# The first sixteen modulation columns of a two-model kernel computed on TensorE

## The edit

The sixteen columns are computed as matmuls. The host puts the weights in their natural layout: first_mods[k] holds the rows 128k to 128k+127 of w_mod[0] and its first 2048 columns. A 128x2x8 table of the two conditions is loaded, put through SiLU on ScalarE into a stationary operand padded with zeros to 32 columns a chunk, and for each of eight chunks k TensorE does four matmuls of 512 columns, each into another group of 32 output partitions of one bank, accumulating over k. VectorE copies the bank to SBUF, TensorE transposes it in four pieces of 128x128, and VectorE adds the bias into the modulation table. The tokens are requested first on ScalarE's queue, at the start; the norm's matmuls stand behind those of k = 6; two streamed weight tiles are requested among the weights' blocks. The products on GpSimd and sums on ScalarE are gone, and the SiLU of the broadcast conditions, which the later modulation tiles of block 0 read, stands behind the second step of the first projection. mod_done now counts from the seventeenth tile on.

```diff
@@ -255,14 +255,17 @@
         late = {n: sem(f"{n}_loaded") for n in ("dft", "small_w", "rope2", "context2", "sgu")}
         w_landed = [sem(f"w_landed{i}") for i in range(RAW)]
         m_landed = [sem(f"m_landed{i}") for i in range(MOD_RING)]
-        m_first = [sem(f"first_modulation_landed{i}") for i in range(4)]
+        m_first = [sem(f"first_modulation_landed{k}") for k in range(KD)]
+        columns_landed, identity_landed = sem("condition_columns_landed"), sem("identity_landed")
+        columns_ready = sem("condition_columns_ready")
+        first_rows, first_turned = sem("first_modulation_rows"), sem("first_modulation_turned")
+        first_summed = sem("first_modulation_summed")
         hi_ready = sem("w_hi_ready")
         lo_ready = sem("w_lo_ready")
         tile_done = sem("tile_done")
         drained = [sem("drained_even"), sem("drained_odd")]
         mod_done = sem("mod_done")
         mod_half = sem("mod_context_done")
-        pooled_first, summed_first = sem("first_products"), sem("first_sums")
         cond_landed = sem("conditions_landed")
         mod_drained = sem("mod_drained")
         silu_ready = sem("silu_ready")
@@ -315,10 +318,13 @@
                                           "mix_lo", "sv_sq", "sv_sum", "ws_r", "gated", "g_ready", "prod", "f_hi", "f_lo", "sv",
                                           "lam"]}
 
-        def mod_first(m):
-
-            return (cbuf[:, m * 1024:(m + 1) * 1024] if m < 12
-                    else l_f[:, (m - 12) * 1024:(m - 11) * 1024])
+        def mod_first(k):
+
+            return cbuf[:, k * 2048:(k + 1) * 2048] if k < 6 else l_f[:, (k - 6) * 2048:(k - 5) * 2048]
+
+        c_raw = h_f[:, 256:272].rearrange("p (k v) -> p k v", k=KD)
+        c_cols = h_f[:, 0:256].rearrange("p (k m) -> p k m", k=KD)
+        mod_rows = h_f[:, 512:1024]
 
 
         def mla_plan(layer):
@@ -467,7 +473,7 @@
 
             def m_step(m, shift=0):
 
-                sp.wait_ge(mod_done, shift + (m + 1))
+                sp.wait_ge(mod_done, shift + (m + 1 - MOD_GROUP))
                 m_load(shift + (m + MOD_RING), m % MOD_RING)
 
             def m_steps(m0, count):
@@ -475,17 +481,22 @@
                     m_step(m)
 
 
+            sp.dma_start(c_raw, a["condition_columns"]).then_inc(columns_landed, 16)
+            for k in range(KD):
+                for half in range(2):
+                    sp.dma_start(mod_first(k)[:, 1024 * half:1024 * half + 1024],
+                                 a["first_mods"][k][:, 1024 * half:1024 * half + 1024])\
+                      .then_inc(m_first[k], 16)
+                if k == 0:
+                    sp.dma_start(ident[:, :], a["identity"]).then_inc(identity_landed, 16)
+                if k == 4:
+                    for n in range(2):
+                        w_load(n, n)
+            for n in range(2, RAW):
+                w_load(n, n)
+            for name, dst in (("pair_swap", swap), ("half_ones", halves), ("channel_dft", chan_dft)):
+                sp.dma_start(dst[:, :], a[name]).then_inc(loaded, 16)
             sp.dma_start(cvec[:, :], a["conditions"][0]).then_inc(cond_landed, 16)
-            for m in range(MOD_GROUP):
-                if m % 4 == 0 and m >= 8:
-                    sp.wait_ge(m_first[m // 4 - 2], 16 * 4)
-                sp.dma_start(mod_first(m), mods[m]).then_inc(m_first[m // 4], 16)
-            sp.wait_ge(m_first[2], 16 * 4)
-            for name, dst in (("identity", ident), ("pair_swap", swap), ("half_ones", halves),
-                              ("channel_dft", chan_dft)):
-                sp.dma_start(dst[:, :], a[name]).then_inc(loaded, 16)
-            for n in range(RAW):
-                w_load(n, n)
             for m in range(MOD_RING):
                 m_load(MOD_GROUP + m, m)
             sp.dma_start(rope[:, 0:NX], a["rope1"]).then_inc(loaded, 16)
@@ -529,7 +540,7 @@
                 m0 += QUARTERS * per
                 if layer == 0:
 
-                    sp.wait_ge(mod_done, m0)
+                    sp.wait_ge(mod_done, m0 - MOD_GROUP)
                     sp.dma_start(cvec[:, :], a["conditions"][1]).then_inc(cond_landed, 16)
             w_steps(N_BLOCK2, N_FFN[0] - N_BLOCK2)
             n = N_FFN[0]
@@ -600,14 +611,6 @@
                         pooled.mark(last)
 
 
-            pool.wait_ge(silu_ready, 1)
-            for i in range(12):
-                m = i // 3 * 4 + i % 3
-                pool.wait_ge(m_first[m // 4], 16 * 4)
-                if i >= 6:
-                    pool.wait_ge(summed_first, i - 5)
-                nc.gpsimd.tensor_tensor(h_f[:, (i % 6) * 1024:(i % 6 + 1) * 1024], mod_first(m),
-                                        cvec[:, D:2 * D], ALU.mult).then_inc(pooled_first, 1)
             for n in range(2):
                 w_low(n, n, False)
             n = 2
@@ -764,30 +767,17 @@
                 pv_hi(len(units) - 1)
 
 
+            act.dma_start(res3, a["tokens"]).then_inc(res_landed, 16)
             act.dma_start(vec[:, :], a["vectors"]).then_inc(vec_landed, 16)
-            act.wait_ge(cond_landed, 16)
-            nc.scalar.activation(cvec[:, :], cvec[:, :], ACT.Silu).then_inc(silu_ready, 1)
-            act.preload_act_table_set(ROOTS)
-            act.wait_ge(m_first[0], 16 * 4)
-            act.dma_start(res3, a["tokens"]).then_inc(res_landed, 16)
-            def sum_product(i):
-
-                x = h_f[:, (i % 6) * 1024:(i % 6 + 1) * 1024]
-                act.wait_ge(pooled_first, i + 1)
-                q = MOD_GROUP + i // 3 * 4 + i % 3
-                nc.scalar.activation(x, x, ACT.Copy, accum_out=dots[:, q:q + 1]).then_inc(summed_first, 1)
-
-            for i in range(6):
-                sum_product(i)
+            act.wait_ge(columns_landed, 16)
+            act.wait_ge(const_ready, 3)
+            nc.scalar.activation(c_cols[:, :, 0:2], c_raw, ACT.Silu).then_inc(columns_ready, 1)
             act.wait_ge(res_landed, 16)
-            for i in range(6, 12):
-                square(0, i - 6, ALL)
-                sum_product(i)
-            for k in (6, 7):
+            for k in range(KD):
                 square(0, k, ALL)
-            act.wait_ge(const_ready, 1)
             split(0)
             split(1)
+            act.preload_act_table_set(ROOTS)
             v = 0
             for layer in (0, 1):
                 s = m1[layer]
@@ -802,12 +792,17 @@
                     act.wait_ge(tile_done, n0 + j + 1)
 
                 at_step(0)
-                if layer:
-                    act.wait_ge(cond_landed, 32)
+                def condition_silu():
+                    act.wait_ge(cond_landed, 16 * (layer + 1))
                     nc.scalar.activation(cvec[:, :], cvec[:, :], ACT.Silu).then_inc(silu_ready, 1)
                     act.preload_act_table_set(ROOTS)
+
+                if layer:
+                    condition_silu()
                 copy_out(t0, lambda x, y: ckv[:, 0, x:y], ALL)
                 at_step(1)
+                if not layer:
+                    condition_silu()
                 for k in range(2):
                     at_step(2 + k)
                     copy_out(t0 + 2 + k, lambda x, y: cq[:, k, x:y], cols)
...
@@ -1333,14 +1328,28 @@
                         turn(i - 1)
                 pv(len(units) - 1)
 
-            pe.wait_ge(const_ready, 2)
+            pe.wait_ge(columns_ready, 1)
+            for k in range(KD):
+                pe.wait_ge(m_first[k], 32)
+                for q in range(4):
+                    mm = pe.matmul(bank(0, 32 * q, 32 * q + 32), c_cols[:, k, :],
+                                   mod_first(k)[:, 512 * q:512 * q + 512], start=(k == 0), stop=(k == 7))
+                if k == 6:
+                    norm(0, ALL)
+            mm.then_inc(first_summed, 1)
+            pe.wait_ge(identity_landed, 16)
+            pe.wait_ge(first_rows, 1)
+            for j in range(4):
+                mm = pe.transpose(bank(1, c0=j * P, c1=j * P + P), mod_rows[:, j * P:j * P + P], ident[:, :])
+            mm.then_inc(first_turned, 1)
             v = 0
             for layer in (0, 1):
                 s = m1[layer]
                 n0 = N_IN[layer]
                 t0 = layer * (IN_TILES + OUT_TILES + 64)
                 cols = ALL if layer == 0 else LAT
-                norm(v, ALL)
+                if layer:
+                    norm(v, ALL)
                 out_at = 8 * 2 * layer
                 v += 1
                 pair(n0, t0, (ALL, ALL), lambda k: pe.wait_ge(norm_out, out_at + k + 1))
@@ -1837,17 +1846,11 @@
                         M(block_, chunk, m, 1 - b), res3[:, m, s0:s1], ALU.mult, ALU.add)
                 last.then_inc(drained[t % 2], 1)
 
-            def mod_tile(m, q, both_, w_tile=None, shift=0):
-
-                if w_tile is None:
-                    j = m % MOD_RING
-                    w_tile = mod_w[:, j * 1024:(j + 1) * 1024]
-                    dve.wait_ge(m_landed[j], shift * 8 + 16 * ((m - MOD_GROUP) // MOD_RING + 1))
-                else:
```

(40 more changed lines are left out.)

## The computation

```python
silu_c, silu_cc = jax.nn.silu(c), jax.nn.silu(c_ctx)          # c: (1, 1024), c_ctx: (1024,)
for l in range(DEPTH):
    mx = jnp.split((silu_c @ w_mod[l] + b_mod[l])[:, None, :], N_MOD, axis=-1)   # w_mod: (2, 1024, 6144)
    mc = jnp.split(silu_cc @ w_mod[l] + b_mod[l], N_MOD, axis=-1)
    zx = modulate(rms_norm(x, norm1_g[l]), mx[0], mx[1]) @ w_in[l]
    zc = modulate(rms_norm(ctx, norm1_g[l]), mc[0], mc[1]) @ w_in[l]
    ...                                                         # mixers, MLPs, residuals

def rms_norm(x, g):
    return x * lax.rsqrt(jnp.mean(jnp.square(x), -1, keepdims=True) + EPS) * g

def modulate(h, shift, scale):
    return h * (1 + scale) + shift
```

## Baseline

| | us |
|---|---|
| time, median of 3 executions | 3048.88 |
| lowest and highest | 3048.24, 3063.21 |
| profiled execution's own time | 3046.95 |
| its span in the profile | 3045.2 |
| busy in the span: PE, DVE, ACT, POOL | 2802.4 (92%), 1729.3, 1096.6, 1151.5 |
| TensorE granted clock, mean | 0.977 |
| matmuls | 13672 |
| chain that ended last | PE 77%, DVE 12%, issue 4%, ACT 4% |

### Profiler output for the unedited kernel

The page is one execution under the profiler, slowest core; times in us unless marked ns, Lnnn a source line. Parts: engine busy times, 40 slices in busy tenths (PEclk is TensorE's granted clock), DMA queues, the critical chain, the costliest instruction groups (busy, mean ns, idle before and its releaser), DMA issues.

```text
span 3045.2 us, 37799 instructions
## 1 busy us (share of the span) xinstructions
PE 2802.4 (92%) x13672; PEld 2207.0 (72%) x13672; DVE 1729.3 (57%) x2436; ACT 1096.6 (36%) x1693; POOL 1151.5 (38%) x545
## 2 busy tenths in 40 slices
PE   1989988999999998989999899788999999899998
PEld 0855567888888764567888678467778779778886
DVE  7849767635446517768655842765662752543143
ACT  4325533221212334533333431574432334343242
POOL 5279412323233259024444332002444443334443
PEclk9999999999999999999999999899999999999999
DMA  6310023323223230034444321001453542222232
GB/s 261 138 70 1 1 90 132 125 97 132 99 100 124 90 111 1 1 118 159 145 152 151 118 70 49 8 1 49 152 191 107 181 156 81 80 87 96 98 96 71
DMA packets 82261, 303.56 MB, mean 100 GB/s; under 512 B 8928, under 2 KB 10464, under 8 KB 81248
## 3 DMA queue, kind: packets, MB, share of 16 engines
q1 hardware_dynamic: 81856, 298.42, 28.5%
q10 hardware_dynamic: 288, 3.55, 0.3%
HBM read 299.83 MB, written 2.10 MB: 99 GB/s over the span
## 4 chain that ended last, share of the span: by engine, by line
PE 77%; DVE 12%; issue 4%; ACT 4%; DMA 1%; POOL 1%; DVEq 0%; SPq 0%; ACTq 0%; POOLq 0%
PE psum L1505 27%; PE psum L1684 12%; PE psum L1217 10%; PE psum L1705 8%; PE psum L1256 3%; PE psum L1237 3%; PE psum L1321 2%; PE psum L1592 2%; PE psum L1295 2%; DVE product_scratch L1855 1%; PE psum L1307 1%; PE psum L1413 1%; DVE mixer_space L2051 1%; DVE scratch L1783 1%; PE psum L1394 1%
## 5 line engine op out<-in xcount | busy, mean ns | idle before, releaser
L563 POOL TENSOR_TENSOR w_lo<-w_raw,w_hi 128x1024 fp32r<-128x1024 f32 x346 | 867.9, 2509 | 1839.3 <-ACT w_hi L637 1839.3
L637 ACT ACTIVATE w_hi<-w_raw 128x1024 fp32r<-128x1024 f32 x346 | 366.9, 1061 | 1289.9 <-PE psum L1505 554.3
L1835 DVE SCALAR_TENSOR_TENSOR residual<-psum,modulation,residual 128x512 f32<-128x512 f32 (+1 forms) x168 | 111.7, 684 | 381.4 <-PE psum L1505 192.6
L1860 DVE CUSTOM_DVE_ANT_0 mod_w<-mod_w,conditions 128x1024 f32<-128x1024 f32 x176 | 277.9, 1579 | 4.4
L1684 PE MATMUL psum<-in_hi,w_hi 128*128 128x512 f32 x672 | 262.6, 391 | 7.7 <-DVE small_w L2342 6.7
L1684 PE MATMUL psum<-in_hi,w_lo 128*128 128x512 f32 x672 | 261.6, 389 | 0.0
L1684 PE MATMUL psum<-in_lo,w_hi 128*128 128x512 f32 x672 | 261.5, 389 | 0.0
L1217 PE MATMUL psum<-in_hi,w_hi 128*128 128x512 f32 (+1 forms) x704 | 238.1, 377 | 7.8 <-DVE in_lo L2401 4.4
L1505 PE MATMUL psum<-hidden_hi,w_hi 128*128 128x512 f32 (+1 forms) x768 | 230.1, 354 | 1.0 <-DVE hidden_lo L2129 0.7
L1217 PE MATMUL psum<-in_lo,w_hi 128*128 128x512 f32 (+1 forms) x704 | 230.2, 366 | 0.0
L1217 PE MATMUL psum<-in_hi,w_lo 128*128 128x512 f32 (+1 forms) x704 | 230.0, 366 | 0.0
(11 more groups left out here) (260 smaller groups left out, 5570.4 us busy)
## 6 DMA issues: line engine op xcount, KB each, us to landing
w_raw<-stream_dram SPq DMA_DIRECT2D x346, 512.0 KB, 4.1
mod_w<-mods_dram SPq DMA_DIRECT2D x176, 512.0 KB, 3.5
mixer_space<-mods_dram SPq DMA_DIRECT2D x12, 512.0 KB, 11.0
small_w<-small_w_dram SPq DMA_DIRECT2D x2, 2048.0 KB, 11.2
in_hi_space<-dft_x_dram SPq DMA_DIRECT2D x2, 2048.0 KB, 9.0
residual<-tokens_dram ACTq DMA_DIRECT2D x1, 3072.0 KB, 13.2
conditions<-conditions_dram SPq DMA_DIRECT2D x2, 1024.0 KB, 5.9
in_lo_space<-mods_dram SPq DMA_DIRECT2D x4, 512.0 KB, 10.5
```

The lines of the kernel that those rows point to most:

```text
L563: nc.gpsimd.tensor_tensor(wlo[:, (j % 2) * 1024:(j % 2 + 1) * 1024], raw3[:, j, :], whi[:, (j % 2) * 1024:(j % 2 + 1) * 1024].bitcast(F32) ...
L637: nc.scalar.activation(whi[:, (j % 2) * 1024:(j % 2 + 1) * 1024], raw3[:, j, :], ACT.Copy).then_inc(hi_ready, 1)
L1835: last = nc.vector.scalar_tensor_tensor(res3[:, m, s0:s1], bank(2 * (t % 2) + b, c1=s1 - s0), M(block_, chunk, m, 1 - b), res3[:, m, s0:s1 ...
L1860: nc.vector.tensor_tensor_reduce(w_tile, w_tile, cvec[:, 0:D], 1.0, 0.0, ALU.mult, ALU.add, dots[:, q:q + 1]).then_inc(mod_done, 1)
```

## Measured

Faster: a run takes 1.0% less time than it did.

| | before | after |
|---|---|---|
| median, us | 3051.82 (4 executions, 3048.24 to 3063.21) | 3023.11 (4, 3022.76 to 3023.91) |
| ratio, 95% interval | | 0.9896 [0.9873, 0.9919] |
| profiled execution, us | 3046.95 | 3022.76 |
| span, us | 3045.2 | 3020.9 |
| first scaling for the first projection, us | 70.92 | 43.41 |

What follows compares the result with a forecast made beforehand. Before the first projection the kernel was taken as bound by VectorE's and GpSimd's products, after the change by 13 MB of transfers. 3048.9 - 26 (earlier scaling) + 1.5 (late SiLU) = 3024 us, between 3017 and 3033.

Steps and rivals of the forecast that it cites:

- What bounded the start before: Until the first projection, VectorE and GpSimd multiply side by side and slow one another, 3.35 us a tile instead of 1.2.
- The transfers bind, 13 MB at 412 GB/s, last block near 34 us: At the start after the change, weights, tokens, streamed tiles and tables take 32 us to transfer; last block near 34.
- The matmuls of a block, 1.9 us warm and 3.9 otherwise: TensorE's four 512-column matmuls per weight block: 1.9 us warm, under the 2.6 us a block lands in, 3.9 otherwise.
- The norm's sums, 4.3 to 7 us, on the path: Between the last blocks' landing and the first scaling, TensorE's norm sums take 4.3 to 7 us.
- Copy, transposes, additions and table, 3.5 us: Before the first scaling, the copy, four transposes, two additions and the gain table take about 3.5 us.
- The late SiLU gives back 1 to 2 us: Among ScalarE's drains of the first projection, the 1.91 us SiLU and two table loads delay VectorE's modulation tiles, 1 to 2 us.
- The rival in the prediction: TensorE stays at its lower rate, falls behind the transfers; projection only 15 us sooner, 3044 us, no change; same 0.09.

Runs made afterwards that it cites:

- VectorE alone: The kernel before with all 32 products of the first sixteen columns on VectorE, GpSimd's twelve and ScalarE's sums taken out; 3050.24 us against 3057.94, ratio 0.998.

## Review

### Why the prediction was right, and where its terms were off

The prediction was that the time falls from 3048.9 to 3024 us, because the first scaling, held up to 70.9 us by VectorE's and GpSimd's multiplications, would start at about 45 us, bound by 13 MB of transfers, and because 1 to 2 us would be given back to the SiLU of the broadcast conditions, which now comes late. The time is 3023.1 us, ratio 0.9896 [0.9873, 0.9919].

**Main cause: the first sixteen modulation columns left VectorE and GpSimd, and what is left is the transfer of their weights.** The first scaling moved from 70.92 to 43.41 us, 27.5 us, and everything behind it up to the first MLP moved by 26.9 to 27.5 with it. With the columns left on VectorE but GpSimd's share of them taken away, the kernel's scaling started at 61.48 us: 9.4 of the 27.5 us were the price of two engines at work beside one another (a pass of 3.35 us instead of 1.22, and a first pass that waited 2.6 us longer, for GpSimd's product), 18.1 came with TensorE.

1. *What bounded the start before* was said rightly, VectorE's passes slowed by GpSimd's. It is now shown by the run without GpSimd's products: 12 passes more on VectorE, and still 9.4 us less. The Trainium skill, "GPSIMD Engine Reference", section "Specifications", says that GpSimd shares its SBUF interfaces with VectorE and that they contend when a VectorE instruction has two SBUF inputs; the trace agrees, 1.22 us alone and 3.36 us beside.
2. *The transfers bind, 13 MB at 412 GB/s, last block near 34 us.* Right in kind. The blocks are the eight pieces of the weights, 1.05 MB each. The seventh, k = 6, was taken at 33.1 us and the last one lands near 36, some 2 us later than forecast (with the norm's sums out of its way it was taken at 36.2). With the two streamed tiles behind the blocks instead of among them, the seventh came 2.5 us sooner and the scaling 3.1.
3. *The matmuls of a block, 1.9 us warm and 3.9 otherwise.* This is the term that was mis-sized, by two errors that cancel in part. The page shows two records for one f32 matmul, and the prediction took each for a matmul, which makes the term too small by half; and it let the four column groups run one after the other, though they go side by side, which makes it 3.4 times too large. What is left is about twice too much. Measured: 1.06 us warm (at the upper clock level) and 1.94 otherwise in four groups, 3.6 us warm in one group. With all four matmuls in one group the scaling started at 53.3 us, and 9.85 us of the gain were gone: 7.7 to the slower matmuls, 2.1 to three further copies, as one group needs four banks of PSUM. The last block's four matmuls took 1.0 us on the path, where the sum had 2 to 4. The Trainium skill, "TensorE: Matmul & The Clock Gate", section "Why this matters for your kernels", has small-M matmuls overlap when each output is placed at its own 32 partitions. The trace agrees, with 3.4 times here for four.
4. *The norm's sums, 4.3 to 7 us, on the path.* Right: 5.2 us. The last block has landed and waits behind them, so the path goes from the seventh block's landing through the sums. With the sums placed behind the fifth block, in the gap that the streamed tiles leave, the scaling started at 39.5.
5. *Copy, transposes, additions and table, 3.5 us.* Too large: 2.2 us measured.
6. *The late SiLU gives back 1 to 2 us.* Wrong, it gave back nothing. ScalarE had finished it at 72.5 us, VectorE was ready for the first modulation tile behind it at 74.8, and the stretch from the end of the projection's first pair of tiles to the next sums that TensorE waited for took 45.6 us in both kernels.
7. *What the prediction did not have*: the two profiled executions differ by 24.2 us, not 27.5. 2.5 us of that went at 2588 us, where TensorE's granted clock fell to 0.50 after a wait of 3.09 us that had left it at 1.00 in the kernel before; the other 0.8 went in small steps. The edit touches nothing there, and a second traced execution of the changed kernel kept its clock and carried 27.2 us to the end. So a gain at the start of 27.5 (1.5 more than forecast), nothing given back by the SiLU (1.5 less) and 3.3 us lost on the way, most of it to the clock, add up to a forecast that is closer than its terms; against medians that themselves contain a spread of some us, the closeness to 1 us is partly luck.

The request of the tokens at the start, the other half of the change, is worth little: with the tokens requested as late as before, the scaling started 1.0 us later. The rival in the prediction, TensorE falling behind at its lower rate, did not come: at a granted clock of 0.50 (1.2 GHz) a block took 1.93 us, less than the 2.56 us in which one lands. With one group, where TensorE did fall behind, it was busy without a gap and from 19.4 us on ran at the upper level.

### What to carry to other kernels

Look at the start of a kernel for work that is small in operations and large in bytes: if VectorE and GpSimd both multiply there, first try to take GpSimd out, then move the reduction to TensorE with the weights in natural layout; four column groups make matmuls with two useful columns of weights cheap enough to follow the transfer (1.06 us a block instead of 3.6). When the transfer has become the bound, place in its gaps all that needs none of its data (here the norm's sums, 3.9 us at the start), or keep other transfers behind it (3.1 us at the start). The two were not run together, and they need not add up: the gap that took the norm's sums is the one that the streamed tiles leave. Count the records per matmul before taking a duration from a row, and judge an edit of 1% by the stage that it moves beside the whole time, as the time has steps of its own.

### What the runs showed of the hardware that was not expected

**Executions 10 us apart with TensorE never idle.** The kernel before, the changed one and most variants had executions about 10 us above their lowest. Traces of such an execution there are of three variants, and in them (the tokens requested late, the two streamed tiles requested behind the blocks, all matmuls of a block in one column group) 9 to 10 us build up evenly over the tiles of the first MLP, 0.96 us in every six tiles (50.9 us instead of 49.9), against the changed kernel. The other five traces (the kernel before, VectorE alone, the norm's sums earlier, the changed kernel twice) need 517.1 to 517.2 us from tile 24 to 84, these three 526.6. Windows in that stretch, first of the changed kernel, then with the streamed tiles behind:

```profile
640.00:740.00 100.00, 100.00 (x579) 88.15 (x578) 51.45 (x68) 20.77 (x27) 32.83 (x12) 1.00 0.36 126
```

```profile
640.00:740.00 100.00, 100.00 (x567) 86.76 (x566) 53.26 (x70) 20.78 (x27) 32.21 (x12) 1.00 0.34 121
```

In 100 us TensorE ran 579 matmuls in the one and 567 in the other, at a granted clock of 1.00 and without idle time in both. The starts in the traces show more: matmuls of 512 and 256 columns follow each other by 230 and 117 ns in turn in the changed kernel, and by 233, 117, 241, 120, 236, 113 ns, over and over, with the streamed tiles behind. The mean is the same in all three slower traces (176.6 ns against 173.3), and ScalarE's and GpSimd's instructions on the same tiles take the same time in both kinds (1.06 and 2.40 us). So TensorE alone is slower, in a fixed pattern; why is open. No execution of the kernel before with the higher time was traced, so that its 10 us lie in the same stretch is likely, not shown.

**The granted clock in a row is not the rate at the start.** The window of 20 to 24 us of the changed kernel shows 1.00, and its blocks take 1.93 us, as long as the one at 33.08 us in the window of 0.50; at 40.13 us, at the upper level, the same eight records take 1.06. The trace holds no record of the clock before 27.0 us (19.4 in the run with one group, the moment at which its matmuls become faster), and a window without a record reads 1.00. From the first record on rows and durations agree:

```profile
27.00:30.40 3.40, 0.23 (x4) 0.00 (x0) 0.00 (x0) 3.05 (x3) 2.61 (x2) 1.00 1.03 410
30.40:37.20 6.80, 6.05 (x20) 1.75 (x21) 0.00 (x0) 0.00 (x0) 2.04 (x1) 0.50 1.02 406
```

Until then the durations tell the level, the row does not.

**The clock after a wait of 3 us can go either way.** All eight traces have the same wait of 3.09 us before the last down projection of the gated mixer. In the kernel before and in one of the changed kernel's two traces the granted clock stayed at 1.00 (2.4 GHz) behind it; in the other six it fell to 0.50 (1.2 GHz), at a cost of 2.4 to 2.5 us. As one and the same kernel did both, the edit does not decide it. The run with the norm's sums earlier lost 1.8 us in the same way near 114 us, after a wait of 2.2 us.
